# A hybrid decoder step on one core: value pages grouped between block steps, keys' first weight tile ahead of the values'

## Chip, cores and metric

The kernel runs on 1 core of one Trainium2 chip. The metric is the device time in microseconds (us). Before the change it is 896.46 us, the median of 3 runs (892.71 to 903.46).

## What is computed

One inference step over 512 prompt tokens and 8 sequences with 8 new tokens each (64 sample tokens), with model width 1024, 16 heads of 64 and a paged cache of 2048 past keys and values per sequence. A gated short-convolution layer comes first. From its output one shared set of keys, values and log-forget values is projected, and one attention layer with its own queries and gate attends to it.

```python
def _shared_kv(h, g, w_kv, f_bias, g_k):
    k, v, f = jnp.split(_rmsnorm(h, g) @ w_kv, [D_ATTN, 2 * D_ATTN], axis=-1)
    k = _rmsnorm(k.reshape(N, L, N_HEADS, HEAD_DIM), g_k)
    logf = jax.nn.log_sigmoid((f + f_bias).astype(jnp.float32))

def _fox_attend(q, fq, qpos, k, v, fk, kpos):
    s = jnp.einsum('nqhd,nkhd->nhqk', q, k) * (HEAD_DIM ** -0.5)
    s = s + (fq[..., :, None] - fk[..., None, :])      # sums of the log-forget values
    p = jax.nn.softmax(jnp.where(kpos <= qpos, s, -inf), axis=-1)
    return jnp.einsum('nhqk,nkhd->nqhd', p, v)

def _fox_layer(x, attend, g, w_in, g_q, w_out):
    q, z = jnp.split(_rmsnorm(x, g) @ w_in, 2, axis=-1)
    o = attend(_rmsnorm(q, g_q))
    return x + (o * jax.nn.silu(z)) @ w_out
```

The prompt attends to itself. The sample tokens attend to their past pages (`cache_k[page_table]`, `cache_v[page_table]`) and to the new tokens.

## The kernel before

Five engine programs are written out by hand and meet only in semaphores: SyncE (`sp`) issues nearly all transfers in one order, GpSimd (`pool`) scales weights, ScalarE (`act`), VectorE (`dve`) and TensorE (`pe`) compute. Every large product is done in three passes, high part times high part, low times high and high times low (`piece`, line 1358: six matmuls for one of the eight slices of 128 of the contraction). The high part of a weight tile is made on ScalarE, the low part on VectorE or GpSimd. There are two slots of weight tiles (`WR` raw, `WH` high, `WL` low).

The stages are the mixer loop (lines 1371 to 1380), the output projection of the first layer, eight query tiles (`query`, line 1440 on TensorE, 768 on ScalarE, 1116 on VectorE), the head loop over 8 pairs of heads (`heads`, line 1484, 805, 1147), and the merge of past and new sample scores with the last projection.

The tiles of the query stage are numbered on: 0 to 7 are queries, 8 and 9 the first values and keys of the head loop (lines 467 to 483, 607 to 610). `b_split` counts finished tiles. In the head loop keys sit in slot 1, values in slot 0, the gate in slot 1.

One turn of the head loop on TensorE, here called pair 0 to pair 7, goes:

- `project(0)`, keys: six pieces, then waits for the spread queries (`b_qc`) and for the suffix sums of this pair (`b_sfx`), one piece more, the bias products from the suffix sums (line 1547), the eighth piece.
- `past_scores(0)` and `past_scores(1)`: 128 matmuls each against past keys, which VectorE has turned in place in the page ring (`turn_keys`), with `project(1)`, values, around them.
- `project(2)`, gate: pieces 0 to 3; then a wait for ScalarE's exponentials of the past scores (`b_es`) and `block_scores(0)`; then the turns of the past probabilities with pieces 4 and 5 between.
- Sixteen value pages (line 1649, four matmuls per page), and between them, by the table `steps` (line 1633), the prompt's blocks: `block_scores`, `block_turn`, `block_out` for r = 0 to 3, and pieces 6 and 7 of the gate. A page frees its ring slot (`b_used`).

VectorE and ScalarE follow the same blocks: `block_max` and `block_divide` with `block_exp` between, and the copies `block_turned` that `block_out` waits for. Between them VectorE turns key pages 0 to 3 of the next pair, makes the low part of the next keys' weights (line 1237), and works on the gate (lines 1231 to 1243); the last product with the gate (line 1257) closes the turn.

SyncE's order in a turn (`next_turn`, line 514, and `values`, line 488): twelve page numbers are read from the page table; 32 key loads, two per ring slot, each slot after its page is used; the outputs of the pair after slot 3; the load of the next suffix sums after slot 8 (line 527); the gate's weights after slot 13; then the bias rows, the values' weights, eight value loads after `past_scores(0)`, the keys' weights, and eight value loads after `past_scores(1)`.

Ahead of the head loop TensorE does `query(6)`, the turns of the forget rows into bank T0 (lines 1472 to 1476), `query(7)`, the sums for it, and waits for VectorE's copies of these rows (`s_fnr`).

Of the kernel before, what the change touches and what calls it, by code (L numbers as in the profile page):

```python
# [23 lines left out]
F32 = mybir.dt.float32  # L24
# [3 lines left out]
ALU = mybir.AluOpType  # L28
# [3 lines left out]
P = 128  # L32
D = 1024
# [80 lines left out]
def build(nc, ctx, x_prompt, x_sample, state_conv, cache_k, cache_v, cache_logf, page_table,  # L114
# [209 lines left out]
    def _(sp):  # L324
# [106 lines left out]
        for n in range(4):  # L431
            if n >= 2:
                sp.wait_ge(b_split, n - 1)
            load_w(wqz, n * P, n % 2)

# [31 lines left out]
        for n in range(4, KT + 3):  # L467
            sp.wait_ge(b_split, n - 1 if n < KT + 2 else n)
            if n < KT:
                load_w(wqz, n * P, n % 2)  # L470
            else:
                if n < KT + 2:
                    load_w(wkv, (D, 0)[n - KT], n - KT)
                else:
                    sp.wait_ge(s_wst[0], 16 * KT)
                    load_pair_w(0, 0, 1)
            if n < KT + 1:
                load_keys(first, 5 + n)
            if n == KT:

                sp.wait_ge(b_proj, 2)
                load_keys(first, 14)
                load_keys(first, 15)
# [81 lines left out]
    def _(pool):  # L565
# [43 lines left out]
        for n in range(10):  # L609
            scale_b(n % 2, n // 2 + 1, G_B if n < KT else G_KV)  # L610
        pool.wait_ge(q_out, KT)
# [36 lines left out]
    def _(act):  # L648
# [99 lines left out]
        act.wait_ge(l_tile, NT * (NSLAB - 1))  # L748
        high_b(0, 0, first_q[0][0])
        high_b(1, 1, first_q[1][0])  # L750

# [16 lines left out]
        def query(m, s):  # L768
            pr, sa = both(C0 * s)
            act.wait_ge(b_proj, m + 1)  # L770
            act.wait_ge(q_ss, m)
            act.activation(prompt2(SQ[:, 0:SEQ]), pr, ACT.Square)
            act.activation(SQ[:, SEQ:TOK], sa, ACT.Square).then_inc(q_sq, 1)
            high_b(m + 2, s)
            act.wait_ge(q_ss, m + 1)
            act.wait_ge(q_out, m)
            act.activation(RR[:, 0:SEQ], PS[:, OP, :], ACT.Ln, bias=EPSB(P), scale=1.0 / HD)
            act.activation(RR[:, SEQ:TOK], PS[:, OS, 0:NS], ACT.Ln, bias=EPSB(P), scale=1.0 / HD).then_inc(q_ln, 1)
            act.wait_ge(q_ln, m + 1)
            act.activation(RR[:, :], RR[:, :], ACT.Exp, scale=-0.5).then_inc(q_rr, 1)  # L780
# [153 lines left out]
    def _(dve):  # L934
# [147 lines left out]
        dve.tensor_tensor(WFL[:, :, :], WFR[:, :, :], WFH[:, :, :].bitcast(F32), ALU.subtract).then_inc(s_wfl, 1)  # L1082
        low_b(0, 0, first_q[0])
        low_b(1, 1, first_q[1])

# [29 lines left out]

        def query(m, s):
            low_b(m + 2, s)
            dve.wait_ge(q_rr, m + 1)
            pr, sa = both(C0 * s)
            dve.scalar_tensor_tensor(prompt2(QF[:, bass.ds(m, 1), 0:SEQ].rearrange("p a n -> p (a n)")), pr, GQ[:, 0:1],  # L1120
                                     prompt2(RR[:, 0:SEQ]), ALU.mult, ALU.mult)
            dve.scalar_tensor_tensor(QF[:, bass.ds(m, 1), SEQ:TOK].rearrange("p a n -> p (a n)"), sa, GQ[:, 0:1],  # L1122
                                     RR[:, SEQ:TOK], ALU.mult, ALU.mult).then_inc(q_out, 1)
# [7 lines left out]
        query(KT - 2, 0)  # L1131
        dve.wait_ge(s_fn, 1)
        ch.link(dve.tensor_copy(LFN[:, 0:QB, :], PS[:, T0, 0:QB * H].rearrange("p (t h) -> p t h", h=H)))
        ch.link(dve.tensor_copy(LFN[0:NS, QB, :], PS[0:NS, T0, QB * H:NT * H]))
        dve.tensor_copy(FQN[:, :, :], PS[:, T0, 128:128 + QB * H].rearrange("p (t h) -> p t h", h=H)).then_inc(s_fnr, 1)
        for n in range(2, 4):
            turn_keys(0, n)
        query(KT - 1, 1)

# [7 lines left out]
        def heads(i, last):  # L1147
# [8 lines left out]

            for n in range(4, 8):
                turn_keys(i, n)
# [59 lines left out]
            block_max(1)  # L1218
            block_turned(0)
            if not last:  # L1220
                turn_keys(i + 1, 0)
            block_max(2)
            block_divide(1)
            block_turned(1)
            if not last:
                turn_keys(i + 1, 1)
            block_divide(2)
            block_max(3)
            pr, sa = both(D0)
            dve.wait_ge(b_zl, i + 1)  # L1230
            dve.scalar_tensor_tensor(prompt2(SZ[:, 0:SEQ]), pr, 0.0, prompt2(SZ[:, 0:SEQ]), ALU.min, ALU.subtract)
            dve.scalar_tensor_tensor(SZ[:, SEQ:TOK], sa, 0.0, SZ[:, SEQ:TOK], ALU.min, ALU.subtract).then_inc(b_zm, 1)
            block_turned(2)
            block_divide(3)
            if not last:
                dve.wait_ge(b_high, KT + 3 * i + 5)
                dve.tensor_tensor(WL[:, 1, :, :], WR[:, 1, :, :], WH[:, 1, :, :].bitcast(F32),
                                  ALU.subtract).then_inc(b_lk, 1)
                turn_keys(i + 1, 2)
            block_turned(3)  # L1240
# [3 lines left out]
            if not last:  # L1244
                turn_keys(i + 1, 3)
            assert t1[0] == 8
# [85 lines left out]
    def _(pe):  # L1332
# [107 lines left out]
        def query(m, s, weights=None):  # L1440
            pe.wait_ge(b_split, m + 1)
            pe.wait_ge(q_out, m - 1)
            for k in range(KT):
                mm = piece(s, k, C0 * s, weights)
                if k == 2:
                    if weights:
                        pe.wait_ge(s_fneg, 1)
                    pe.wait_ge(q_sq, m)
                    pe.wait_ge(q_rr, m - 1)
                    q_sum()  # L1450
# [15 lines left out]
        with pe.Fori(1, KT // 2 - 1) as j:  # L1466
            for s in range(2):
                query(2 * j + s, s)
        query(KT - 2, 0)
        pe.wait_ge(s_ft, 1)  # L1470
        pe.wait_ge(s_co, 1)
# [4 lines left out]
        mm.then_inc(s_fn, 1)  # L1476
        query(KT - 1, 1)
        pe.wait_ge(q_sq, KT)
        pe.wait_ge(q_rr, KT - 1)
        q_sum()  # L1480
        pe.wait_ge(s_fnr, 1)


        def heads(i):
# [58 lines left out]
            pe.wait_ge(b_sfx, 16 * (i + 1))  # L1543
            project(0, [KT - 2])
            for g in range(4):
                for j in range(4):
# [70 lines left out]
            rows_turned(VT)  # L1617
            project(2, [0, 1, 2, 3])

# [5 lines left out]
            for g in range(4):  # L1625
# [5 lines left out]
                if g in (1, 2):  # L1631
                    project(2, [3 + g])
            steps = {0: [(block_scores, 1)], 3: [(block_turn, 0)], 4: [(block_scores, 2)], 5: [(block_out, 0)],
                     7: [(block_turn, 1)], 8: [(block_scores, 3), (block_out, 1)], 10: [(block_turn, 2)],
                     12: [(block_out, 2)], 13: [(block_turn, 3)], 15: [(block_out, 3)]}
            for k in range(NPG):
                for step, r in steps.get(k, []):
                    step(r)
                if k in (1, 2):
                    project(2, [5 + k])  # L1640
                pe.wait_ge(b_page[k], 48 * (i + 1))
# [6 lines left out]
                for j in range(4):  # L1648
# [3 lines left out]
                                   start=(k == 0), stop=(k == NPG - 1), tile_position=(0, 32 * j))  # L1652
                mm.then_inc(b_used, 1)
            assert t0[0] == t1[0] == 8

        pe.wait_ge(s_each, 2)
        pe.wait_ge(b_split, KT + 2)
        with pe.Fori(0, NB) as i:
# [115 lines left out]
```

## Time and profile before

| | |
|---|---|
| median of 3 runs | 896.46 us (892.71 to 903.46) |
| the profiled execution | 898.2 us, of it the span of the trace 896.4 us |
| TensorE matmul busy, share of the span | 840.6 us, 94% |
| VectorE, ScalarE, GpSimd | 57%, 44%, 19% |
| mean granted TensorE clock | 0.99 |
| moved by DMA | 223.18 MB, mean 249 GB/s |

The profile is of one execution. Times of rows are counted from the start of its span. A clock of 1.00 is 2.4 GHz, 0.50 is 1.2 GHz. In the timeline a row gives start, length, engine, line, operation, output and inputs, the shape and the number of instructions that were drawn together; the bracket says how long the engine stood idle before it, and what ended that. Matmuls overlap, so the distance from start to start says more than the length.

### The profile page before, as it was taken

To read this page: it belongs to the slowest core of one execution; us is meant where nothing else is said; L and a number is where in the kernel's file an instruction comes from. 1 tells how busy PE (TensorE), PEld (TensorE's weight loads), DVE (VectorE), ACT (ScalarE), POOL (GpSimd) and SP (SyncE) were. 2 spreads that over 40 slices of the span, in tenths; PEclk is the share of its full clock that TensorE was granted. 3 is DMA by queue.
4 is the path that set the end of the run, shared out by engine and by line. 5 is a ranking of instruction groups with operands and counts; after the bars stand their busy time and mean duration, and the time that the engine had idled before them with its cause. 6 is when DMAs were issued, how large, how long until landed. Compare 5 with 4: busy or idle time off the path is not lost.

```text
span 896.4 us, 23144 instructions
## 1 busy us (share of the span) xinstructions
PE 840.6 (94%) x8644; PEld 703.0 (78%) x8644; DVE 514.8 (57%) x986; ACT 398.3 (44%) x907; POOL 166.0 (19%) x117
## 2 busy tenths in 40 slices
PE   3899999999999899899899999999999999997998
PEld 2899999999999899776575766767667676774998
DVE  4755455444644642655647758585684856847631
ACT  4455665565323444525335344452543526345210
POOL 2234323433152013120020110202001020110000
PEclk9999999999999999999799999999999999998999
DMA  7456757765363745367998999999999999994212
GB/s 218 105 181 208 231 172 228 211 209 181 109 170 94 271 148 188 94 240 282 325 346 275 383 372 338 407 316 394 348 347 409 291 402 334 373 375 141 92 48 106
DMA packets 154532, 223.18 MB, mean 249 GB/s; under 512 B 11487, under 2 KB 94096, under 8 KB 154370
## 3 DMA queue, kind: packets, MB, share of 16 engines
q1 hardware_dynamic: 153586, 220.12, 71.7%
q0 software_dynamic: 912, 2.62, 1.1%
q8 instruction: 20, 0.33, 0.1%
q14 instruction: 14, 0.11, 0.0%
HBM read 200.01 MB, written 22.69 MB: 248 GB/s over the span
## 4 chain that ended last, share of the span: by engine, by line
PE 74%; SPq 7%; DVE 6%; DMA 6%; issue 4%; ACT 2%; POOL 0%; DVEq 0%; ACTq 0%; POOLq 0%
PE psum L1364 40%; PE psum L1390 12%; PE psum L1525 8%; DMA suffix<-suffix_scratch 4%; PE psum L1334 4%; PE psum L1649 3%; SPq L423 2%; SPq L415 2%; SPq L428 1%; DMA w_raw<-in_a_w_in 1%; DVE tiny L1173 1%; PE psum L1609 1%; PE psum L1587 1%; PE psum L1533 1%; PE psum L1547 1%
## 5 line engine op out<-in xcount | busy, mean ns | idle before, releaser
L1364 PE MATMUL psum<-xn_high,w_high 128*128 128x256 f32 x992 | 227.8, 312 | 10.0 <-DMA suffix<-suffix_scratch 5.5
L1364 PE MATMUL psum<-xn_low,w_high 128*128 128x256 f32 x992 | 214.5, 298 | 0.0
L1364 PE MATMUL psum<-xn_high,w_low 128*128 128x256 f32 x992 | 214.2, 298 | 0.0
L1364 PEld LDWEIGHTS psum<-xn_high,w_high 128*128 128x128 f32 x992 | 166.4, 191 | 39.2 <-issue 36.9
L1364 PEld LDWEIGHTS psum<-xn_high,w_low 128*128 128x128 f32 x992 | 168.9, 191 | 0.0
L1364 PEld LDWEIGHTS psum<-xn_low,w_high 128*128 128x128 f32 x992 | 168.8, 191 | 0.0
L1114 DVE STREAM_TRANSPOSE page_ring<-page_ring 128x1024 f32<-128x1024 f32 x128 | 149.3, 1215 | 3.3 <-DMA page_ring<-in_cache_k 2.9
L975 DVE TENSOR_TENSOR w_low<-w_raw,w_high 128x1024 fp32r<-128x1024 f32 x32 | 43.2, 1350 | 87.3 <-ACT w_high L681 87.2
L1649 PE MATMUL psum<-page_ring,p_turned 128*32 128x256 f32 x1024 | 75.2, 388 | 0.0
L583 POOL TENSOR_TENSOR w_raw<-w_raw,gains 128x1024 f32<-128x1024 f32 x30 | 59.9, 2006 | 75.2 <-DMA w_raw<-in_a_w_in 75.2
L1525 PE MATMUL psum<-page_ring,q_current 32*32 32x512 f32 x2048 | 73.4, 613 | 0.0
L615 POOL TENSOR_TENSOR w_low<-w_raw,w_high 128x1024 fp32r<-128x1024 f32 x15 | 35.8, 2388 | 192.3 <-ACT w_high L821 159.5
L681 ACT ACTIVATE w_high<-w_raw 128x1024 fp32r<-128x1024 f32 x32 | 33.9, 1060 | 52.6 <-PE psum L1364 26.9
L1525 PEld LDWEIGHTS psum<-page_ring,q_current 32*32 32x32 f32 x2048 | 34.2, 104 | 27.4 <-issue 18.1
L710 ACT ACTIVATE w_stage<-w_stage,gains 128x128 f32<-128x128 f32 x176 | 53.7, 391 | 0.0
L1649 PEld LDWEIGHTS psum<-page_ring,p_turned 128*32 128x32 f32 x1024 | 23.4, 108 | 20.6 <-issue 13.4
L607 POOL TENSOR_TENSOR w_raw<-w_raw,gains 128x1024 f32<-128x1024 f32 x10 | 18.9, 1897 | 83.6 <-DMA w_raw<-in_b_w_in 72.6
L797 ACT ACTIVATE q_current<-queries 32x64 f32 (+1 forms) x128 | 32.5, 254 | 4.0 <-DVE queries L1122 1.0
L627 POOL COPY q_t<-queries 128x512 f32 x7 | 4.3, 611 | 156.2 <-PE psum L1591 156.2
L1155 DVE COPY probs_t<-psum 128x512 f32<-128x512 f32 (+3 forms) x32 | 15.4, 481 | 26.6 <-PE psum L1334 26.6
L818 ACT ACTIVATE squares<-psum 128x512 f32<-128x512 f32 x8 | 4.8, 597 | 57.6 <-DVE k_t L1163 57.6
L855 ACT ACTIVATE probs_odd<-probs_odd,tiny 128x384 f32<-128x384 f32 (+1 forms) x32 | 16.0, 501 | 31.2 <-DVE tiny L1196 31.2
(252 smaller groups left out, 1471.8 us busy)
## 6 DMA issues: line engine op xcount, KB each, us to landing
page_ring<-in_cache_k SPq DMA_DIRECT2D x256, 256.0 KB, 5.5
page_ring<-in_cache_v SPq DMA_DIRECT2D x128, 512.0 KB, 8.6
w_raw<-in_a_w_in SPq DMA_DIRECT2D x32, 512.0 KB, 4.5
w_scratch<-w_stage SPq DMA_DIRECT2D x22, 512.0 KB, 5.1
w_raw<-w_scratch SPq DMA_DIRECT2D x22, 512.0 KB, 9.9
w_stage<-in_kv_w SPq DMA_DIRECT2D x14, 512.0 KB, 5.5
w_stage<-in_b_w_in SPq DMA_DIRECT2D x8, 512.0 KB, 6.1
w_raw<-in_a_w_out SPq DMA_DIRECT2D x4, 1024.0 KB, 5.2
```

Source lines behind the costliest of these rows:

```text
L583: pool.tensor_tensor(WR[:, q % 2, :, :], WR[:, q % 2, :, :], gain(G_A), ALU.mult).then_inc(a_scaled, 1)
L615: return pool.tensor_tensor(WL[:, slot, :, :], WR[:, slot, :, :], WH[:, slot, :, :].bitcast(F32), ALU.subtract)
L681: act.activation(WH[:, slot, :, :], WR[:, slot, :, :], ACT.Copy).then_inc(a_high, 1)
L710: scaled = act.activation(STG[q][:, k, :], STG[q][:, k, :], ACT.Copy, scale=GAIN[:, g:g + 1])
L797: act.activation(QC[32 * g:32 * g + 32, :, :].rearrange("p j (m c) -> p j m c", m=2)[:, :, :, base:base + NQ], src.rearrange("p (m j) q -> ...
L975: dve.tensor_tensor(WL[:, slot, :, :], WR[:, slot, :, :], WH[:, slot, :, :].bitcast(F32), ALU.subtract).then_inc(a_split, 1)
L1114: dve.transpose(ring[:, n, :], ring[:, n, :]).then_inc(b_turned, 1)
L1334: return pe.transpose(out, src, CT[0:r, C_ID:C_ID + r])
L1364: mm = pe.matmul(PS[:, bank + h, 0:c.stop - c.start], w[:, k, :], x[:, k, c], start=(k == 0 and n == 0), stop=(k == KT - 1 and n == 2))
L1390: mm = pe.matmul(PS[0:r, bank, 0:SLAB], x[:, k, toks(t)], wp[:, k, :], start=(k == 0 and p == 0), stop=(k == KT - 1 and p == 2))
L1525: mm = pe.matmul(PS[32 * j:32 * j + 32, T0 + g, :].rearrange("p (n k) -> p n k", k=32), QC[32 * g:32 * g + 32, j, 64 * h + 32 * a:64 * h + ...
L1649: mm = pe.matmul(PS[32 * j:32 * j + 32, OS, 0:4 * HD].rearrange("p (a n) -> p a n", a=2), PTS[:, k, 32 * j:32 * j + 32], ring[:, k, :].rea ...
```

## The change

The value pages go between the block steps in groups (2, 2, 3, 4, 2, 3) instead of one or two at a time, `block_out(3)` comes after the last page, and five pieces of the gate come ahead of `block_scores(0)` instead of four. VectorE divides a block before it takes the next maximum, makes the low part of the keys' weights early, turns one key page between the blocks and two at the end (0 to 2 in place of 0 to 3), so that the next turn begins with pages 3 to 7. Ahead of the loop the slots of all ten weight tiles change places, tile 8 is the keys and tile 9 the values, the forget rows are turned after the last query, and the wait for their copies moves to the bias products.

```diff
@@ SyncE
-            load_w(wqz, n * P, n % 2)
+            load_w(wqz, n * P, 1 - n % 2)
...
         for n in range(4, KT + 3):
-            sp.wait_ge(b_split, n - 1 if n < KT + 2 else n)
+            sp.wait_ge(b_split, n - 1)
             if n < KT:
-                load_w(wqz, n * P, n % 2)
+                load_w(wqz, n * P, 1 - n % 2)
             else:
                 if n < KT + 2:
-                    load_w(wkv, (D, 0)[n - KT], n - KT)
+                    load_w(wkv, (0, D)[n - KT], 1 - n % 2)
@@ GpSimd and ScalarE: scale_b and high_b with slot 1 - n % 2 likewise
...
@@ VectorE
-        def query(m, s):
-            low_b(m + 2, s)
+        def query(m, s, between=None):
+            low_b(m + 2, 1 - s)
+            if between:
+                between()
             dve.wait_ge(q_rr, m + 1)
...
         query(KT - 2, 0)
-        dve.wait_ge(s_fn, 1)
...
-        for n in range(2, 4):
-            turn_keys(0, n)
-        query(KT - 1, 1)
+        def forget_rows():
+            dve.wait_ge(s_fn, 1)
...
+        turn_keys(0, 2)
+        query(KT - 1, 1, forget_rows)
...
-            for n in range(4, 8):
+            for n in range(3, 8):
                 turn_keys(i, n)
...
             block_divide(0)
             block_max(1)
             block_turned(0)
+            block_divide(1)
+            block_max(2)
+            if not last:
+                dve.wait_ge(b_high, KT + 3 * i + 5)
+                dve.tensor_tensor(WL[:, 1, :, :], WR[:, 1, :, :], WH[:, 1, :, :].bitcast(F32),
+                                  ALU.subtract).then_inc(b_lk, 1)
+            block_turned(1)
+            block_divide(2)
+            block_max(3)
             if not last:
                 turn_keys(i + 1, 0)
-            block_max(2)
-            block_divide(1)
-            block_turned(1)
-            if not last:
-                turn_keys(i + 1, 1)
-            block_divide(2)
-            block_max(3)
+            block_turned(2)
+            block_divide(3)
             pr, sa = both(D0)
             dve.wait_ge(b_zl, i + 1)
...
-            block_turned(2)
-            block_divide(3)
-            if not last:
-                dve.wait_ge(b_high, KT + 3 * i + 5)
-                dve.tensor_tensor(WL[:, 1, :, :], WR[:, 1, :, :], WH[:, 1, :, :].bitcast(F32),
-                                  ALU.subtract).then_inc(b_lk, 1)
-                turn_keys(i + 1, 2)
             block_turned(3)
...
             if not last:
-                turn_keys(i + 1, 3)
+                for n in range(1, 3):
+                    turn_keys(i + 1, n)
@@ TensorE
-                mm = piece(s, k, C0 * s, weights)
+                mm = piece(1 - s, k, C0 * s, weights)
...
         query(KT - 2, 0)
+        query(KT - 1, 1)
+
         pe.wait_ge(s_ft, 1)
...
         mm.then_inc(s_fn, 1)
-        query(KT - 1, 1)
         pe.wait_ge(q_sq, KT)
         pe.wait_ge(q_rr, KT - 1)
         q_sum()
-        pe.wait_ge(s_fnr, 1)
...
             project(0, [KT - 2])
+            pe.wait_ge(s_fnr, 1)
...
-            project(2, [0, 1, 2, 3])
+            project(2, [0, 1, 2, 3, 4])
...
-                    project(2, [3 + g])
-            steps = {0: [(block_scores, 1)], 3: [(block_turn, 0)], 4: [(block_scores, 2)], 5: [(block_out, 0)],
-                     7: [(block_turn, 1)], 8: [(block_scores, 3), (block_out, 1)], 10: [(block_turn, 2)],
-                     12: [(block_out, 2)], 13: [(block_turn, 3)], 15: [(block_out, 3)]}
-            for k in range(NPG):
-                for step, r in steps.get(k, []):
-                    step(r)
-                if k in (1, 2):
-                    project(2, [5 + k])
+                    project(2, [4 + g])
+
+            def page(k):
                 pe.wait_ge(b_page[k], 48 * (i + 1))
...
+            block_scores(1)
+            page(0)
+            page(1)
+            block_turn(0)
+            project(2, [7])
+            page(2)
+            page(3)
+            block_scores(2)
+            block_out(0)
+            for k in range(4, 7):
+                page(k)
+            block_turn(1)
+            block_scores(3)
+            block_out(1)
+            for k in range(7, 11):
+                page(k)
+            block_turn(2)
+            for k in range(11, 13):
+                page(k)
+            block_out(2)
+            block_turn(3)
+            for k in range(13, NPG):
+                page(k)
+            block_out(3)
...
-        pe.wait_ge(b_split, KT + 2)
+        pe.wait_ge(b_split, KT + 1)
+        pe.wait_ge(q_out, KT - 1)
         with pe.Fori(0, NB) as i:
```

## Rows read from the trace of the kernel before

**Rows 1.** Page, part 4: chain that ended last, by line.

```profile
PE psum L1364 40%; PE psum L1390 12%; PE psum L1525 8%; DMA suffix<-suffix_scratch 4%; PE psum L1334 4%; PE psum L1649 3%; SPq L423 2%; SPq L415 2%; SPq L428 1%; DMA w_raw<-in_a_w_in 1%; DVE tiny L1173 1%; PE psum L1609 1%; PE psum L1587 1%; PE psum L1533 1%; PE psum L1547 1%
```

**Rows 2.** Waits of TensorE: us in total, times, longest.

```profile
PE psum L1364 <- DMA suffix<-suffix_scratch: 5.5, 5, 3.0
...
PE psum L1334 <- DVE probs_odd L1204: 2.3, 2, 1.2
```

**Rows 3.** Waits of SyncE's queue from 376 to 800 us, line 423.

```profile
SPq L423 <- PE psum L1649: 0.9, 1, 0.9
```

**Rows 4.** SyncE's timeline, four pairs; last line: suffix loads, six pairs.

```profile
400.39 5.03 SPq L428 DMA_DIRECT2D page_ring<-in_cache_v  x8
...
430.86 0.34 SPq L402 DMA_DIRECT2D suffix<-suffix_scratch  x1
...
462.93 5.01 SPq L428 DMA_DIRECT2D page_ring<-in_cache_v  x8
...
572.60 3.66 SPq L428 DMA_DIRECT2D page_ring<-in_cache_v  x8
...
600.08 0.34 SPq L402 DMA_DIRECT2D suffix<-suffix_scratch  x1
...
626.43 3.65 SPq L428 DMA_DIRECT2D page_ring<-in_cache_v  x8
...
DMA to landing us min/median/max: 6.1/6.8/7.6
```

**Rows 5.** TensorE's timeline: a wait at 290, and products needing the suffix.

```profile
292.88 1.09 PE L1334 MATMUL psum<-constants,x_scaled_odd 128*128 128x128 f32 x8 [2.09 <-DVE x_scaled_odd L954]
...
438.60 0.82 PE L1364 MATMUL psum<-xn_high,w_high 128*128 128x256 f32 x2 [2.99 <-DMA suffix<-suffix_scratch]
...
606.41 0.50 PE L1364 MATMUL psum<-xn_high,w_high 128*128 128x256 f32 x2
...
716.25 0.50 PE L1364 MATMUL psum<-xn_high,w_high 128*128 128x256 f32 x2 [1.20 <-DMA suffix<-suffix_scratch]
```

**Rows 6.** Stretches: busy time by engine, then granted clock, DMA share, GB/s.

```profile
292.00:294.00 2.00, 1.12 (x10) 1.13 (x11) 1.86 (x7) 0.00 (x0) 0.27 (x1) 1.00 0.00 0
438.00:440.00 2.00, 1.40 (x6) 1.43 (x6) 0.00 (x0) 0.00 (x0) 0.00 (x0) 0.50 1.06 388
```

**Rows 7.** TensorE's timeline, pair 3 among the pages.

```profile
577.25 0.92 PE L1587 MATMUL psum<-k_t,q_t 64*128 64x384 f32 x4 [0.78 <-ACT sample_scores L844]
...
583.21 0.64 PE L1649 MATMUL psum<-page_ring,p_turned 128*32 128x256 f32 x8
583.78 0.53 PE L1364 MATMUL psum<-xn_high,w_high 128*128 128x256 f32 x2
...
590.95 1.07 PE L1649 MATMUL psum<-page_ring,p_turned 128*32 128x256 f32 x16
591.95 0.88 PE L1334 MATMUL psum<-constants,probs_odd 128*128 128x128 f32 x6
...
600.53 0.44 PE L1609 MATMUL psum<-probs_t,v_rows 128*64 128x128 f32 x4 [0.44 <-DVE probs_t L1155]
```

**Rows 8.** VectorE's timeline, end of pair 3, start of pair 4.

```profile
598.97 1.24 DVE L1114 STREAM_TRANSPOSE page_ring<-page_ring 128x1024 f32<-128x1024 f32 x1
...
609.44 0.75 DVE L1162 TENSOR_SCALAR k_t<-psum,gains 128x512 f32<-128x512 f32 x1 [2.08 <-PE psum L1364]
```

**Rows 9.** TensorE's timeline ahead of the head loop.

```profile
362.23 0.45 PE L1334 MATMUL psum<-constants,f_log 16*128 16x16 f32 x5
...
362.87 0.53 PE L1364 MATMUL psum<-xn_high,w_high 128*128 128x256 f32 x2
...
374.04 0.50 PE L1364 MATMUL psum<-xn_high,w_high 128*128 128x256 f32 x2 [1.28 <-DVE w_low L1059]
...
380.32 0.50 PE L1364 MATMUL psum<-xn_high,w_high 128*128 128x256 f32 x2 [1.25 <-ACT q_current L797]
```

**Rows 10.** ScalarE's timeline, pair 7.

```profile
816.22 0.28 ACT L812 ACTIVATE probs_t<-psum 128x128 f32<-128x128 f32 x1 [1.68 <-PE psum L1334]
```

More of the change, by code:

```diff
@@ L609, in _ @@
         for n in range(10):
-            scale_b(n % 2, n // 2 + 1, G_B if n < KT else G_KV)
+            scale_b(1 - n % 2, n // 2 + 1, G_B if n < KT else G_KV)
         pool.wait_ge(q_out, KT)
@@ L748, in _ @@
         act.wait_ge(l_tile, NT * (NSLAB - 1))
-        high_b(0, 0, first_q[0][0])
-        high_b(1, 1, first_q[1][0])
+        high_b(0, 1, first_q[0][0])
+        high_b(1, 0, first_q[1][0])
         act.preload_act_table_set("sqrt_and_friends")
@@ L773, in query @@
             act.activation(SQ[:, SEQ:TOK], sa, ACT.Square).then_inc(q_sq, 1)
-            high_b(m + 2, s)
+            high_b(m + 2, 1 - s)
             act.wait_ge(q_ss, m + 1)
@@ L1082, in _ @@
         dve.tensor_tensor(WFL[:, :, :], WFR[:, :, :], WFH[:, :, :].bitcast(F32), ALU.subtract).then_inc(s_wfl, 1)
-        low_b(0, 0, first_q[0])
-        low_b(1, 1, first_q[1])
+        low_b(0, 1, first_q[0])
+        low_b(1, 0, first_q[1])
         dve.wait_ge(s_wst[0], 16 * KT)
@@ L1131, in _ @@
         query(KT - 2, 0)
-        dve.wait_ge(s_fn, 1)
-        ch.link(dve.tensor_copy(LFN[:, 0:QB, :], PS[:, T0, 0:QB * H].rearrange("p (t h) -> p t h", h=H)))
-        ch.link(dve.tensor_copy(LFN[0:NS, QB, :], PS[0:NS, T0, QB * H:NT * H]))
-        dve.tensor_copy(FQN[:, :, :], PS[:, T0, 128:128 + QB * H].rearrange("p (t h) -> p t h", h=H)).then_inc(s_fnr, 1)
-        for n in range(2, 4):
-            turn_keys(0, n)
-        query(KT - 1, 1)
+        def forget_rows():
+            dve.wait_ge(s_fn, 1)
+            ch.link(dve.tensor_copy(LFN[:, 0:QB, :], PS[:, T0, 0:QB * H].rearrange("p (t h) -> p t h", h=H)))
+            ch.link(dve.tensor_copy(LFN[0:NS, QB, :], PS[0:NS, T0, QB * H:NT * H]))
+            dve.tensor_copy(FQN[:, :, :],
+                            PS[:, T0, 128:128 + QB * H].rearrange("p (t h) -> p t h", h=H)).then_inc(s_fnr, 1)
+        turn_keys(0, 2)
+        query(KT - 1, 1, forget_rows)
         dve.wait_ge(s_ck, 16 * KT)
```

## The prediction

> **What bounds the kernel now.** I read the views from the end backwards. The chain of work that ended last shows TensorE almost everywhere, but also a transfer, the suffix sums, with 4%, and SyncE's queue [rows 1]. So the head loop, whose matmuls look packed, has a second track. TensorE's waits say where the two meet: 5.5 us on the suffix in five waits, and 2.3 us on VectorE's divisions in two [rows 2].
>
> The second track is SyncE. It issues transfers one after another, and its waits show that a value page still in use held back a key load only once, for 0.9 us [rows 3]. Its own list for pair 3 runs from the second half of the values at 572.60 to the suffix at 600.08: 27.5 us. In pair 0, where those eight values alone took 5.03 us, it is 430.86 - 400.39 = 30.5 us. The suffix lands 6.1 to 7.6 us after its issue [rows 4]. This stretch starts with the end of `past_scores(1)`, which `values` waits for. So one pair is a ring: SyncE 27.5, landing 6.1 to 7.6, then TensorE from the suffix to the end of the next `past_scores(1)`, 626.43 - 606.41 = 20.0 us [rows 4, 5]. That makes 53.6 to 55.1 us, whatever TensorE does in the other part of the pair. TensorE's own way through the other part, from the end of `past_scores(1)` to the first product that needs the suffix, is 606.41 - 572.60 = 33.8 us in pair 3, which shows no wait there [rows 4, 5]. SyncE's 27.5 and a landing of 6.1 to 7.6 are 33.6 to 35.1. Today the two tracks are nearly level in all but pair 0, where TensorE waited 2.99 us [rows 5].
>
> What followed that wait matters. The granted clock was 0.50 (1.2 GHz) from 438 to 440 [rows 6], and from the suffix to the end of `past_scores(1)` it took 462.93 - 438.60 = 24.3 us in place of 20.0: one such fall costs 4.3 us [rows 4, 5]. After a wait of 2.09 us, long before the loop, the clock stood at 1.00 [rows 5, 6].
>
> **The change part by part.** *Pages in groups, five gate pieces first (lines 1618 to 1653).* One page alone takes 583.78 - 583.21 = 0.57 us to the next start, two together 591.95 - 590.95 = 1.00, so a page costs 0.43 and each group 0.14 on top [rows 7]. Twelve groups become six: -0.84. The steps between (turn, scores, out, a gate piece) now more often stand next to each other. No row shows that price alone; I bound it by nothing and by the same 0.14 each, six times, 0 to 0.84, and take 0.34, nearer to nothing, as steps of different shapes still follow each other. The fifth gate piece goes into the 0.78 us that TensorE waits for ScalarE's exponentials ahead of `block_scores(0)`: -0.78, and nothing at worst. The last group, 13 to 15 (3 x 0.43), stands between `block_turn(3)` and `block_out(3)`, where 0.44 us were waited: -0.44 [rows 7]. In all 0.84 + 0.34 + 0.78 + 0.44 = 2.4 us less TensorE time per pair. From below, if grouping buys nothing, 1.2; from above 2.9. The first page ends as early as before, as the fifth piece fills a wait and the next two only take each other's places, so SyncE gets no earlier start from it.
>
> *VectorE's order.* The low part of the keys' weights moves up, one transpose (1.24) stays between the blocks in place of three, and the copy for `block_out(3)`, which stood right behind one, is early. Worked out step by step, the tightest place is `block_out(1)`, which has only `block_scores(3)` between its turn and itself: 0 to 0.3 us late, and 0.4 us like the old wait if VectorE comes late [rows 7]. One transpose more stands at the loop's head. VectorE waited 2.08 us for the keys there, so it costs nothing, and 1.24 without that cover [rows 8].
>
> *First weight tiles.* The keys' tile is made one step earlier. Its load, scaling and two halves only change slots, SyncE's queue has the same loads, and the first gate tile may be loaded one split sooner. The 1.28 us that TensorE waited for the values' low part go. The forget-gate turns (362.87 - 362.23 = 0.64) move behind `query(KT - 1)`, into the wait for the squares, so the last query and with it the spread of the queries on ScalarE come 0.6 us earlier. But that spread is what TensorE waits for next, 1.25 us before 380.32 [rows 9]. The six pieces ahead of it start 1.28 + 0.64 = 1.9 us sooner, the spread 0.6: the wait grows to 2.6 us in one piece at least. Matmul ends are modelled, and the sums before may let the pieces start up to 0.7 sooner still: 2.6 to 3.2, I take 3.1. The new waits on `s_fnr` and `q_out` are met before TensorE gets there (three small copies of VectorE, behind the low part of the last tile); the bias products of pair 0 stand behind the first, and late it would cost what it is late. SyncE's two stores of log-forget rows wait for the same copies, and behind them nothing is due before `past_scores(0)`.
>
> *Sum.* Without the clock: -0.6 at the start; in the loop only what TensorE was the later track, -0.3 for the two pairs without a wait; in the last pair, where no suffix follows, the end hangs on ScalarE's copy after `block_turn(3)` (it waited 1.68 us for it [rows 10]), which comes 1.9 us earlier, the 2.4 less what lies behind that turn. In all -2.8. The rest, 2.4 us in each of seven pairs, turns into waits for the suffix: pair 0 from 2.99 to over 5, pair 5 from 1.20 to 3.6 [rows 5]. The other three share the remaining 1.3 us: pairs 2 and 4 come to 2.7 to 3.1, and pair 1 to some 3.7, as a stall of 1.1 on VectorE's division (behind a transpose that waited for its page and now stands later) goes as well [rows 2]. The two pairs without a wait come to 2.3. By the nearest rows 2.99 fell and 2.09 did not [rows 5, 6]. Pair 0 fell already. Over 2.99 lie the start, pairs 1 and 5, and I count one of pairs 2 and 4: four new falls, 4 x 4.3 = +17.2. Bounds: none to seven, 0 to +30. Net +14.4 on the profiled execution's own 898.2 us (its span of 896.4 and 1.8 around it): 912.6. It lay 1.7 above the median of the runs shown, 896.46, so 911.
>
> **Rivals.** *The waits come, the clock holds.* For it: a wait of 2.09 us did not lower it. Against it: 2.99 us did, and I expect four at or above that. Then only -2.8 is left: 896.5 - 2.8 = 893.7.
>
> *The gain comes through.* SyncE would have to reach the suffix sooner, or the suffix not wait in its queue; SyncE's queue, free of waits for pages and still 27.5 us long, speaks against it [rows 3, 4]. If it were so, 8 x 2.4 = 19 us go: 877. This is the case on the other side, and it decides at the suffix's issue: much earlier than 27 us after the end of `past_scores(1)`. By the Trainium skill, DMA: Bandwidth & Descriptors, section Issuing engines are not separate DMA queues, the sequencer's time to start a transfer is usually small beside the transfer itself, which would favour this case; the trace disagrees for this queue, where 27.5 us of issuing stand beside a landing of 6.1 to 7.6 [rows 4].
>
> *New waits among the blocks.* If VectorE's new order makes two steps late by 0.4 to 0.6 us, the gain per pair falls to about 1.4, the waits for the suffix to 1.3 to 2.7, and only the start and one pair fall: 896.5 + 8.6 - 2 = 903. For it speaks the thin margin at `block_out(1)`; against it, that the divisions are ready one page group ahead.
>
> **Numbers.** Forecast 0.55, clock holds 0.22, new waits 0.16, gain through 0.07. About 1% is what a measurement of this kernel can tell from no change. Of the forecast nearly all is slower by over 1% (above 905.4), of new waits a quarter: 0.58. Faster (below 887.5) is most of the gain coming through: 0.06. The rest, 0.36, is within 1%. The likeliest case alone spans three to six new falls, 906 to 920; the range for 8 in 10 goes down to the first rival and up to nearly seven: 891 to 923.
>
> **What would show it.** Right: a group of two pages takes 1.00 and one of four about 1.9; TensorE reaches the product that needs the suffix 31.4 us after `past_scores(1)` in place of 33.8, and then waits 2 to 4 us in nearly every pair; the suffix is still issued about 27.5 us after `past_scores(1)`; the granted clock is 0.50 for several us in four or so more places, and a pair with a fall takes about 58 us in place of 54; the wait before the spread of the queries is near 3 us. Wrong: the suffix issued earlier, a clock of 1.00 throughout, or new waits inside the page stretch.

## The result and the profile after

The changed kernel takes 921.14 us (median of 4 runs, 916.45 to 924.36) beside 898.65 us for the kernel before in the same comparison (892.71 to 903.46). The ratio is 1.029 with a 95% interval of 1.025 to 1.034: slower by 2.9% (the two medians alone, 22.5 us apart, give 2.5%), where 1.6% (911 beside 896.5) was forecast. The time lies just above the 906 to 920 of the likeliest case. The profiled execution took 924.36 us, its span is 922.5 us against 896.4, and the mean granted clock is 0.963 against 0.99.

TensorE's waits after the change; each row gives us in total, times, and the longest:

```profile
PE psum L1368 <- DMA suffix<-suffix_scratch: 29.8, 7, 5.3
...
PE psum L1368 <- ACT q_current L798: 2.8, 1, 2.8
...
PE psum L1338 <- DVE probs L1210: 0.3, 1, 0.3
PE psum L1614 <- ACT probs_t L813: 0.2, 1, 0.2
```

The suffix goes from 5.5 us in five waits [rows 2] to 29.8 in seven. The 2.3 us on VectorE's divisions [rows 2] and the 0.78 and 0.44 ahead of `block_scores(0)` and `block_out(3)` [rows 7] are gone, and what is new among the blocks is 0.3 + 0.2 us. So TensorE's part of the change works; in the loop, the waits have moved to one place. TensorE's timeline shows them, with the page groups of pair 2 between them:

```profile
381.61 0.51 PE L1368 MATMUL psum<-xn_high,w_high 128*128 128x256 f32 x2 [2.77 <-ACT q_current L798]
...
439.94 0.55 PE L1368 MATMUL psum<-xn_high,w_high 128*128 128x256 f32 x1 [5.32 <-DMA suffix<-suffix_scratch]
...
499.60 0.82 PE L1368 MATMUL psum<-xn_high,w_high 128*128 128x256 f32 x2 [4.41 <-DMA suffix<-suffix_scratch]
...
533.30 1.07 PE L1648 MATMUL psum<-page_ring,p_turned 128*32 128x256 f32 x16
534.30 1.09 PE L1338 MATMUL psum<-constants,probs 128*128 128x128 f32 x8
...
542.85 1.93 PE L1648 MATMUL psum<-page_ring,p_turned 128*32 128x256 f32 x32
544.72 0.66 PE L1338 MATMUL psum<-constants,probs 128*128 128x128 f32 x4
...
558.38 0.82 PE L1368 MATMUL psum<-xn_high,w_high 128*128 128x256 f32 x2 [4.25 <-DMA suffix<-suffix_scratch]
...
618.35 0.51 PE L1368 MATMUL psum<-xn_high,w_high 128*128 128x256 f32 x2 [4.27 <-DMA suffix<-suffix_scratch]
...
678.10 0.82 PE L1368 MATMUL psum<-xn_high,w_high 128*128 128x256 f32 x2 [5.23 <-DMA suffix<-suffix_scratch]
...
737.80 0.50 PE L1368 MATMUL psum<-xn_high,w_high 128*128 128x256 f32 x2 [4.16 <-DMA suffix<-suffix_scratch]
...
794.52 0.50 PE L1368 MATMUL psum<-xn_high,w_high 128*128 128x256 f32 x2 [2.17 <-DMA suffix<-suffix_scratch]
```

A group of two pages takes 534.30 - 533.30 = 1.00 us to the next start, one of four 544.72 - 542.85 = 1.87. The start wait is 2.77, and the loop's are 2.17 to 5.32. SyncE's timeline, which starts each pair at the second half of the values and gives the other track:

```profile
403.19 4.75 SPq L428 DMA_DIRECT2D page_ring<-in_cache_v  x8
...
522.69 4.83 SPq L428 DMA_DIRECT2D page_ring<-in_cache_v  x8
...
582.64 4.84 SPq L428 DMA_DIRECT2D page_ring<-in_cache_v  x8
595.99 6.80 SPq L423 DMA_DIRECT2D page_ring<-in_cache_k  x8
...
611.61 0.34 SPq L402 DMA_DIRECT2D suffix<-suffix_scratch  x1
...
641.43 4.57 SPq L428 DMA_DIRECT2D page_ring<-in_cache_v  x8
...
760.91 4.04 SPq L428 DMA_DIRECT2D page_ring<-in_cache_v  x8
```

From the values at 522.69 TensorE reaches the product that needs the suffix at 558.38 - 4.25 = 554.13: 31.4 us, in place of 33.8 [rows 4, 5]. Between 582.64 and 611.61 lie 29.0 us of SyncE, in place of 27.5 [rows 4]. Over the first six pairs this stretch was 28.3 to 29.2. The eight value issues at its head explain most of the excess: 4.84 us in place of 3.66. The time from the suffix's issue to its landing was a little longer too (6.1/6.8/7.6 before [rows 4]):

```profile
DMA to landing us min/median/max: 6.6/6.9/8.1
```

Last, the granted clock (the column after the five engines' busy times) in stretches at the end of each of the eight waits, the start first:

```profile
383.60:386.80 3.20, 3.20 (x42) 1.86 (x39) 1.40 (x3) 0.43 (x1) 0.00 (x0) 0.50 0.02 5
...
438.20:448.20 10.00, 8.26 (x89) 4.57 (x93) 2.88 (x4) 0.89 (x3) 0.00 (x0) 0.50 1.05 371
499.70:506.20 6.50, 6.50 (x60) 3.68 (x61) 1.22 (x3) 0.25 (x1) 0.00 (x0) 0.50 1.05 390
557.70:567.70 10.00, 9.32 (x104) 5.09 (x115) 3.94 (x5) 1.77 (x3) 0.48 (x1) 0.50 1.05 388
619.10:625.70 6.60, 6.60 (x74) 3.13 (x88) 2.52 (x4) 0.71 (x2) 0.00 (x0) 0.50 1.05 391
677.10:687.10 10.00, 9.01 (x94) 4.83 (x96) 3.62 (x5) 1.77 (x3) 0.20 (x1) 0.50 1.05 390
738.60:745.20 6.60, 6.60 (x73) 3.13 (x88) 2.59 (x4) 0.71 (x2) 0.00 (x0) 0.50 1.05 391
796.60:799.80 3.20, 3.20 (x38) 1.75 (x39) 1.52 (x3) 0.46 (x1) 0.00 (x0) 0.50 1.05 387
```

Every wait has its stretch at 1.2 GHz, for 3.2 to 10 us, called a fall here; the loop of before had one. The three of 10 us begin before their waits have ended (at 439.94, 558.38 and 678.10): there the clock was down already when the work came. From the suffix to the next second values the pair that starts at 558.38 takes 582.64 - 558.38 = 24.3 us, the one at 618.35 takes 641.43 - 618.35 = 23.1, in place of 20.0 [rows 4, 5]: a fall of 10 us costs 4.3, one of 6.5 costs 3.1. The start's, of 3.2, costs 1.5 (worked out below).

Where did the 922.5 - 896.4 = 26.1 us come from? The kernel before starts the second values of pair 6 here:

```profile
736.32 3.65 SPq L428 DMA_DIRECT2D page_ring<-in_cache_v  x8
```

From pair 0 to pair 6 that is 736.32 - 400.39 = 335.9 us before [rows 4] and 760.91 - 403.19 = 357.7 after: 21.8 us of the 26.1. Five new falls, two long and three short in the stretches above, make 2 x 4.3 + 3 x 3.1 = 17.9 of it. Of the remaining 3.9, SyncE's longer stretches make 3.3: the six of them were 172.8 us in all, in place of 169.5. A pair like pair 3 grew by 1.5; the first two had been long before as well. Ahead of pair 0 lie 403.19 - 400.39 = 2.8 us, of which 2.1 had come before the two kernels' starts differ (the last sums of squares ahead of the new order begin at 349.75 and 351.88). Most of these 2.1 are a fall at 295 to 298, in work that is the same in both kernels, so they belong to this execution and not to the change; the row stands below. Behind pair 6 lie 1.5, the fall of the last pair among them.

### The profile page after: what moved, and what is told of

Read it like the earlier page. It is cut to its first block, busy times and chain, and to the rows that moved or that the text cites. A ratio compares the mean times of both kernels' runs of the same rounds, so it can differ in the third digit from the quotient of the medians.

```text
span 922.5 us, 23144 instructions
## 1 busy us (share of the span) xinstructions
PE 851.9 (92%) x8644; PEld 718.6 (78%) x8644; DVE 518.8 (56%) x986; ACT 397.9 (43%) x907; POOL 166.9 (18%) x117
## 4 chain that ended last, share of the span: by engine, by line
PE 70%; SPq 12%; DMA 7%; issue 4%; DVE 4%; ACT 2%; POOL 0%; ACTq 0%; DVEq 0%; POOLq 0%
PE psum L1368 39%; PE psum L1394 11%; PE psum L1529 9%; DMA suffix<-suffix_scratch 5%; SPq L423 5%; SPq L415 3%; PE psum L1338 3%; PE psum L1648 2%; SPq L428 2%; PE psum L1552 1%; DMA w_raw<-in_a_w_in 1%; PE psum L1537 1%; PE psum L1442 1%; PE psum L1614 1%; PE psum L1592 1%
## 5 line engine op out<-in xcount | busy, mean ns | idle before, releaser
L1368 PE MATMUL psum<-xn_high,w_high 128*128 128x256 f32 x992 | 230.4, 315 | 34.6 <-DMA suffix<-suffix_scratch 29.8
L1368 PE MATMUL psum<-xn_high,w_low 128*128 128x256 f32 x992 | 217.1, 302 | 0.0
L1368 PEld LDWEIGHTS psum<-xn_high,w_high 128*128 128x128 f32 x992 | 168.9, 194 | 57.3 <-issue 55.1
L1368 PEld LDWEIGHTS psum<-xn_high,w_low 128*128 128x128 f32 x992 | 171.6, 194 | 0.0
L1368 PEld LDWEIGHTS psum<-xn_low,w_high 128*128 128x128 f32 x992 | 171.5, 194 | 0.0
L1529 PE MATMUL psum<-page_ring,q_current 32*32 32x512 f32 x2048 | 81.4, 678 | 0.0
L1648 PE MATMUL psum<-page_ring,p_turned 128*32 128x256 f32 x1024 | 65.2, 384 | 0.0
L1648 PEld LDWEIGHTS psum<-page_ring,p_turned 128*32 128x32 f32 x1024 | 28.4, 109 | 21.2 <-issue 6.7
L1168 DVE TENSOR_SCALAR k_t<-psum,gains 128x512 f32<-128x512 f32 x8 | 6.0, 751 | 44.3 <-PE psum L1368 44.3
L845 ACT ACTIVATE sample_scores<-psum,tiny 128x512 f32<-128x512 f32 x32 | 21.5, 685 | 15.3 <-DVE tiny L1181 15.3
```

The lines of the kernel that those rows point to most:

```text
L1368: mm = pe.matmul(PS[:, bank + h, 0:c.stop - c.start], w[:, k, :], x[:, k, c], start=(k == 0 and n == 0), stop=(k == KT - 1 and n == 2))
L1529: mm = pe.matmul(PS[32 * j:32 * j + 32, T0 + g, :].rearrange("p (n k) -> p n k", k=32), QC[32 * g:32 * g + 32, j, 64 * h + 32 * a:64 * h + ...
L1648: mm = pe.matmul(PS[32 * j:32 * j + 32, OS, 0:4 * HD].rearrange("p (a n) -> p a n", a=2), PTS[:, k, 32 * j:32 * j + 32], ring[:, k, :].rea ...
```

## The experiments

**The loop without the start (e1).** The loop of the change with the start of before:

```diff
-            load_w(wqz, n * P, 1 - n % 2)
+            load_w(wqz, n * P, n % 2)
...
-        query(KT - 1, 1, forget_rows)
+        query(KT - 1, 1)
```

> The change's head loop with the start of the kernel before (weight tiles in their old slots, values' tile first, forget rows turned ahead of the last query). Ring theory (TensorE's saved time turns into a wait for the suffix that SyncE's queue sets, the wait lowers the clock): the loop behaves as in the changed kernel, six or seven falls, waits of 4 to 5 us; only the fall ahead of the loop goes: 915 to 921 us. Start theory (the new order of the first weight tiles costs the time): back to 895 to 901. Order theory (the new order in the loop costs the time by itself, the clock is a by-product): 915 to 921 too.

Measured: 917.4 us, ratio 1.022 (1.016 to 1.028). The suffix is waited for as in the changed kernel, here 28.0 us in seven waits of 2.5 to 5.5, and the clock fell at all seven:

```profile
PE psum L1365 <- DMA suffix<-suffix_scratch: 28.0, 7, 5.5
```

So nearly all the loss sits in the loop. The 3.7 us less than the changed kernel are the start, at most.

**The same waits, filled (e2).** The changed kernel with 18 products that compute nothing ahead of the wait for the suffix:

```diff
+            for n in range(18):
+                pe.matmul(PS[:, T0, 0:HALF], WH[:, 1, n % KT, :], XH[:, n % KT, 0:HALF], start=True, stop=True)
             pe.wait_ge(b_sfx, 16 * (i + 1))
```

> The changed kernel with 18 extra products (128x256, result not used, some 2.4 us at full clock) ahead of the wait for the suffix, so that TensorE has work in most of that wait. Ring theory: the waits fall to 0 to 2 us in all but the first pair, the granted clock stays at 1.00 in most pairs, and the time goes back to 895 to 904 although work was added; SyncE's stretch from past_scores(1) to the suffix goes back to 27.5 us if the slow clock is what lengthened it, and stays at 28.3 to 29 if the new order does. Order theory: no faster than the changed kernel, 918 to 935.

Measured: 903.03 us, ratio 1.006 (1.002 to 1.009). Work was added, and the kernel became 18 us faster than the changed one. TensorE's waits in it:

```profile
PE psum L1368 <- DMA suffix<-suffix_scratch: 10.5, 7, 4.0
```

SyncE's timeline, pair 2, from the second values to the suffix:

```profile
519.70 3.66 SPq L428 DMA_DIRECT2D page_ring<-in_cache_v  x8
...
547.33 0.38 SPq L402 DMA_DIRECT2D suffix<-suffix_scratch  x1
```

The stretch behind the end of that pair's wait, with the granted clock at 1.00:

```profile
554.00:560.00 6.00, 6.00 (x128) 3.65 (x130) 3.27 (x5) 0.71 (x2) 0.00 (x0) 1.00 1.06 391
```

The low clock is therefore a cause and no companion: nothing was taken from TensorE's work, its waits were filled, and only pair 0, with a wait of 4.0 that the filling left, still fell within the loop. And SyncE's stretch is back at 547.33 - 519.70 = 27.6 us with value issues of 3.66: the longer issues of the changed kernel came with its low clock. How much of the 18 us is this shorter stretch, 1.3 us in pair 2, and how much the faster products, the run doesn't separate.

**The suffix first (e3, e4).** SyncE issues the suffix ahead of the first key page, not behind the ninth; e3 in the changed kernel, e4 in the kernel before:

```diff
-                if n == 8:
+                if n == 0:
...
                     load_suffix(i + 1)
```

(with these lines ahead of `load_keys`).

> The changed kernel with the load of the next suffix sums issued ahead of the first key load of the pair in place of after the ninth slot. Ring theory: the suffix has landed before TensorE comes, no wait for it, no fall in the loop, and a pair takes TensorE's own 31.4 + 20.0 = 51.4 us in place of 54: 868 to 880 us, faster than both kernels; next late would be the key pages. Order theory: 912 to 924. In between, if the key loads, half a us later each, become the bound: about 897.

> The kernel before with the same early suffix load. Ring theory: the 5.5 us of waits and one fall (4.3 us) go, and TensorE's own 33.8 + 20.0 = 53.8 us a pair is left: 885 to 891. If the suffix is no bound there: 894 to 900.

Measured: e3 891.77 us, ratio 0.995 (0.992 to 0.998), where 868 to 880 was expected; e4 895.1 us, ratio 0.997 (0.993 to 1.001), where 885 to 891 was. With the suffix early, the changed kernel no longer waits for it and is 0.5% below the kernel before, but another wait stands behind. TensorE's waits in e3:

```profile
PE psum L1368 <- DVE page_ring L1115: 12.8, 7, 3.9
```

One of them in TensorE's timeline:

```profile
548.64 0.54 PE L1368 MATMUL psum<-xn_high,w_high 128*128 128x256 f32 x2 [1.48 <-DVE page_ring L1115]
```

The stretches of that wait and behind it, the granted clock in the third column from the end:

```profile
547.20:548.60 1.40, 0.00 (x0) 0.00 (x0) 1.39 (x2) 0.00 (x0) 0.00 (x0) 1.00 1.05 394
550.20:553.20 3.00, 3.00 (x67) 1.25 (x37) 3.00 (x5) 0.71 (x2) 0.00 (x0) 0.50 1.06 393
```

TensorE now waits 1.48 us in six pairs for VectorE's transposes of the first eight pages: the change left five of them to the loop's head in place of four, and they are next late (that the fifth page makes the wait is read from the order of the code, not tested by itself). The clock falls even behind that wait, for over 3 us in five of the six; in the sixth it held. In e4 the next late thing is another one: TensorE waits 9.7 us in seven for VectorE's division, which stands behind the transposes between the blocks. With the change's VectorE order, in e3, 0.3 us of that wait is left; without it the early suffix gains the kernel before next to nothing.

**The suffix later, without the change (e5).** The kernel before, with the suffix two key pages later:

```diff
-                if n == 8:
+                if n == 10:
```

> The kernel before with one edit: SyncE issues the suffix after the key pages of slot 10 instead of slot 8, two pages (some 2 us) later; nothing of the change is in it. Theory (the suffix comes from SyncE's serial stretch and TensorE's clock falls at a wait of more than about 2 us): waits for the suffix of 1.5 to 4 us in six or seven pairs, low clock behind four or more of them that the kernel before does not have, and 908 us (902 to 918), so that a kernel without the change shows the loss of the change. Rival (the loss of the change is in its order of TensorE's and VectorE's work): the waits grow by some 2 us in seven pairs at most where they exist, the clock stays, and the time is under 903 us.

Measured: 940.38 us, ratio 1.050 (1.046 to 1.054). The direction is the theory's, the size is far outside its band. TensorE's waits:

```profile
PE psum L1364 <- DMA suffix<-suffix_scratch: 25.9, 7, 4.3
```

A stretch behind the wait of pair 2, which was 4.12 us long:

```profile
562.00:566.00 4.00, 4.00 (x38) 2.05 (x46) 0.65 (x1) 0.00 (x0) 0.00 (x0) 0.50 1.04 394
```

All seven waits, 2.9 to 4.3 us long, fell, where I had counted four or more. So two page loads of SyncE, with TensorE's work untouched, cost a kernel without the change 940.4 - 897.9 = 42 us: 25.9 - 5.5 = 20 us of waits [rows 2], and six new falls. From the suffix to the next second values pair 1 took 21.5 us, pairs 2 to 4 23.1 and pair 5 23.9, in place of 20.0, so five of the falls cost 1.5 + 3 x 3.1 + 3.9 = 14.7. The rest, with the sixth fall, isn't taken apart. It is the loss of the change, without the change, in one edit.

**The start alone (e6).** The start of the change with the loop of before, the reverse of e1:

> The start of the change alone (the keys' weight tile ahead of the values', the forget rows' copies behind the last query), with the loop of before. Theory (the start costs by the wait of some 2.8 us for the current queries and the fall of the clock behind it): one wait of 2.5 to 3 us at 379 to 382, low clock for some 3.4 us behind it, and 900 us (897 to 904) beside some 897 for the kernel before. Rival (the start does what my forecast of it said, 0.6 us less, and the fall is bought with the shorter preparation): 894 to 897 us. In both the loop's waits for the suffix stay as before, 5 to 8 us in all.

Measured: 899.65 us, ratio 1.000 (0.997 to 1.004). The wait is there, 2.73 us, ending at 381.06, and the clock is low in a stretch behind it:

```profile
383.00:386.00 3.00, 3.00 (x42) 1.91 (x39) 0.94 (x3) 0.00 (x0) 0.00 (x0) 0.50 0.02 5
```

What the fall costs and what the shorter preparation gives cancel within the measurement. The time lies in the theory's band, but with this interval the rival's 0.6 us of gain isn't excluded. Nor is it quite the loop of before: the suffix was waited for 8.8 us in seven, where 5 to 8 was expected, and the clock fell once more, behind 1.41 us in pair 4.

**Without the 1.48 us waits (e7, e8).** From e3, once with 13 products that compute nothing ahead of the wait for the transposes (e7), once with the wait moved behind four of the six products of the keys' eighth piece (e8; the expectation calls it a gate piece):

```diff
+            pe.wait_ge(b_gf, i)
+            pe.wait_ge(b_sot, i)
+            for n in range(13):
+                pe.matmul(PS[:, OP, 0:HALF], WH[:, 1, n % KT, :], XH[:, n % KT, 0:HALF], start=True, stop=True)
             pe.wait_ge(b_turned, NPG * i + 8)
```

```diff
-            pe.wait_ge(b_turned, NPG * i + 8)
-            project(0, [KT - 1])
+            project(0, [KT - 1], (b_turned, NPG * i + 8))
```

> The changed kernel with the suffix transfer first among the key pages (as in e3), and with 13 extra 128x256 products, some 1.45 us, ahead of the wait for VectorE's transposes, into a bank that is rewritten later; they compute nothing that is used. Theory (what is left of the loss in e3 is the clock that falls behind its waits of 1.48 us): no wait over 0.5 us there, no low clock in the loop but in the first pair, and 879 us (873 to 884). Rival (the waits of 1.48 us cost only themselves and the low stretches behind them slow work that has slack): 889 to 893 us, as e3.

> The changed kernel with the suffix transfer first among the key pages (as in e3), and the wait for VectorE's transposes moved behind the first four of the six products of the last gate piece, some 0.7 us of work. Theory (clock): the wait falls from 1.48 to some 0.75 us, the clock holds in most pairs, and the time is 877 us (871 to 884), more than the 7 x 0.7 = 5 us that the shorter waits alone give. Rival (the clock behind the waits costs nothing, or still falls at 0.75 us): 885 to 888 us.

Measured: e7 884.89 us, ratio 0.988 (0.984 to 0.991); e8 882.89 us, ratio 0.985 (0.981 to 0.988). In e7 TensorE is busy throughout the turn from pair 1 to pair 2, and the clock stays up in that stretch:

```profile
540.00:553.00 13.00, 13.00 (x202) 9.72 (x201) 11.85 (x13) 2.90 (x11) 0.00 (x0) 1.00 1.04 387
```

In e8 TensorE's waits, and one of them in its timeline, are half as long:

```profile
PE psum L1370 <- DVE page_ring L1115: 6.6, 7, 2.1
...
548.32 0.54 PE L1370 MATMUL psum<-xn_high,w_low 128*128 128x256 f32 x2 [0.75 <-DVE page_ring L1115]
```

e7 only fills the wait, so its 891.77 - 884.89 = 6.9 us are the clock alone: five falls behind 1.48 us, and pair 0's behind 3.9, which e7 doesn't have either. I had expected 12, and the time lies just above the theory's band. SyncE's timeline of e3 prices one such fall:

```profile
513.96 3.65 SPq L428 DMA_DIRECT2D page_ring<-in_cache_v  x8
...
568.26 3.65 SPq L428 DMA_DIRECT2D page_ring<-in_cache_v  x8
...
621.03 3.66 SPq L428 DMA_DIRECT2D page_ring<-in_cache_v  x8
```

The pair with the fall took 568.26 - 513.96 = 54.3 us, the next, the one in which the clock held behind the same wait, 621.03 - 568.26 = 52.8: 1.5 us for a fall. e8 gains 8.9, more than the 12.8 - 6.6 = 6.2 by which the waits shrank, and behind them only pair 0 still fell.

**The suffix two pages earlier (e9).** The changed kernel, the mirror of e5:

```diff
-                if n == 8:
+                if n == 6:
```

> The changed kernel with the suffix transfer behind the key pages of slot 6 instead of slot 8, some 2.2 us earlier in SyncE's stretch. Theory (the loop is a ring in which SyncE's stretch and TensorE's stretch race; a wait pulls the clock down, and with a held clock SyncE's eight value issues take 3.66 us again): the waits for the suffix in the loop shrink from 4 to 5 us to under 1.2 us but for pairs 0 and 1, the value issues take 3.65 to 3.75 us, low clock behind at most three waits, and 891 us (884 to 899), some 30 us below the changed kernel for 7 x 2.2 = 15 us of earlier suffix. Rival (only the wait itself counts, the low clock is slack): 921 - 15 = 906 us or more (903 to 910), with value issues of 4.3 us and over as in the changed kernel.

Measured: 890.0 us, ratio 0.991 (0.988 to 0.994). TensorE's waits:

```profile
PE psum L1368 <- DMA suffix<-suffix_scratch: 6.4, 5, 2.9
...
PE psum L1368 <- DVE page_ring L1115: 4.6, 6, 1.3
```

SyncE's timeline, pair 2:

```profile
513.76 3.66 SPq L428 DMA_DIRECT2D page_ring<-in_cache_v  x8
...
539.14 0.34 SPq L402 DMA_DIRECT2D suffix<-suffix_scratch  x1
```

An edit that brings the suffix two page loads forward gives the changed kernel 31 us, twice the 7 x 2.2 = 15 that the transfer comes earlier. The stretch is 539.14 - 513.76 = 25.4 us, shorter by the two pages (2.2) and by the value issues (4.8 to 3.66); the rival's 906 is out. Low clock stood behind three waits of the loop, pair 0's of 2.9 and two of 1.34 and 1.20 on the transposes. Pair 3 waited 1.52 for the suffix, more than the 1.2 expected, and its clock held.

**The best of both (e10).** e8 with the start of the kernel before:

> The kernel of e8 (loop of the change, suffix first, split wait) with the start of the kernel before. Theory (the new start costs by the fall of the clock behind its 2.7 us wait, as the 3.7 us between e1 and the changed kernel suggest): no low clock at 375 to 390, and 879.5 us (876 to 882). Rival (the start is worth nothing either way, as e6 measured): 883 us (881.5 to 886).

Measured: 880.73 us, ratio 0.981 (0.975 to 0.987). No clock falls at the start any more, and only pair 0 falls in the loop. The stretch around the start's wait, which is 1.22 us here:

```profile
375.00:390.00 15.00, 13.78 (x201) 9.82 (x200) 13.15 (x17) 6.11 (x21) 3.01 (x2) 1.00 0.41 128
```

The time lies in the theory's band. This is the fastest kernel of the study: 18 us below the kernel before and 40 below the changed one. Beside e8 the start makes 2.2 us; the intervals of the two overlap.

## Why the prediction was off

**What held.** TensorE's gain was 2.4 us per pair (31.4 in place of 33.8) as summed, with groups of 1.00 and 1.87 us; that it fits so closely is partly luck, as 0.34 of it was picked between 0 and 0.84. It did not come through, since the suffix ended each pair. No wait of more than 0.3 us appeared among the blocks. The start wait was 2.77 (forecast 3.1), and up to the keys' seventh piece, which waits for the spread queries, the new start saved 0.8 us against 0.6 forecast (from the sum of squares at 349.75 to 380.32 before, from 351.88 to 381.61 after); then its fall took 1.5 (400.39 - 380.32 = 20.1 us to the second values before, 403.19 - 381.61 = 21.6 after).

**What failed.** The term "four new falls, 4 x 4.3 = +17.2" was mis-sized, above all in its count. I took 2.99 (fell) and 2.09 (did not) [rows 5, 6] as ends between which a wait decides, and put three of the loop's seven waits on the safe side. After the change the start and all seven waits of the loop fell: seven new ones beside pair 0's, even the one of 2.17. The count of the upper bound came, its +30 did not, since not every fall costs 4.3: 1.5 at the start, 3.1 in three pairs, 4.3 in two, and for the last pair 1.5 as an estimate, from the start's stretch of the same length. That makes 20.9.

The row that I took for the safe end was no bound. The same wait, in work that is the same in both kernels, was 2.29 us in the profile of the changed kernel, and the clock fell:

```profile
293.51 1.10 PE L1338 MATMUL psum<-constants,x_scaled_odd 128*128 128x128 f32 x8 [2.29 <-DVE x_scaled_odd L955]
...
295.00:298.00 3.00, 3.00 (x16) 3.00 (x15) 1.56 (x2) 2.00 (x4) 0.00 (x0) 0.50 0.34 119
```

In the twelve profiles of this case that wait lasted 2.09 to 2.39 us, and the clock fell at it in nine of them; it held at 2.09 (before), 2.29 (e1) and 2.39 (e5). So the row showed one outcome of a wait that mostly falls. e3 likewise fell behind 1.48 us in five pairs of six, and held in the sixth behind the same 1.48.

**What was missing.** I kept SyncE's stretch at 27.5 us, though the value issues of the first two pairs already took 5.03 and 5.01 [rows 4]. It became 28.3 to 29.2, 3.3 us in all, and the suffix landed up to 8.1 us after its issue, where 7.6 was my upper end. So the waits were 4.2 to 5.3, the last one 2.17, where 2.3 to 3.7 (pair 0 over 5) were forecast. Of the 8 us between the 22.5 measured and the 14.4 forecast, the falls make 20.9 - 17.2 = 3.7 and SyncE's stretch 3.3, by the rows of the profiled execution.

Why the issues lengthen stays open. In e2 and e9, where TensorE's clock mostly held, they took 3.65 to 3.74 us from pair 1 on, so in the changed kernel the longer ones went along with the low clock. But the low clock by itself doesn't explain them: in e1, where all seven waits fell as well, they took 3.65 to 4.33 from pair 2 on and the stretch 27.4 to 28.3, and e4 had one of 4.58 in a pair at a clock of 1.00. e1's last three waits were 4.1 to 4.3 even so, as the suffix came 7.3 to 8.3 us after its issue. That a wait lengthens the next one by way of the clock is therefore not shown.

Of the rivals, "the clock holds" fell with the changed kernel's own rows of 0.50; e2, where the waits are filled and the clock held in all but pair 0, gives 903. "New waits among the blocks" fell too: they are 0.3 + 0.2 us. "The gain comes through" is right about the work and wrong about this kernel: it comes through when the suffix is issued early and the next wait is shortened, 898 to 883 in e8, most of the 19 us that the rival priced. The Trainium skill, DMA: Bandwidth & Descriptors, section Issuing engines are not separate DMA queues, takes the time to start a transfer for usually small beside the transfer. For this transfer the trace agrees: the issue took 0.34 us and the product that waited for it came 6.7 us later (611.61 to 618.35). The prediction held that sentence against the whole 27.5 us of SyncE's list, which is another thing, and not all of it is issuing: of the 29.0 us in the changed kernel, 8.5 lie between the last value issue and the first key load (582.64 + 4.84 to 595.99), where SyncE reads page numbers. Moving the transfer within this list took the kernel from 921 to 890 (e9). The Trainium skill, TensorE: Matmul & The Clock Gate, section HAM oscillation, describes a matmul loop that waits for a transfer in every tile and runs each tile's first products at the low clock; all seven pairs of the changed kernel's trace that wait for the suffix agree.

## What to carry to other kernels

Before work is taken out of the engine that looks busiest, find the other track of the loop's ring: a saving on one side becomes a wait on the other, and on TensorE a wait costs itself and the slow products behind it, so a saving can come out as a loss. Price waits of 2 us and more in such a loop as if each one fell, not by the one row that did not, and look for the transfer's place in its queue first: two page loads earlier made the changed kernel 31 us faster, two later made the kernel before 42 us slower.

## What the runs showed of the hardware

The clock fell behind waits of 1.48 us in five pairs of six (e3), of 1.41 (e6) and 1.20 (e9), and stayed up behind one of 1.52 (e9), 1.75 (e2), 2.09 (before [rows 5, 6]) and 2.39 (e5), so the length of a wait alone didn't decide, and the "about 2 us" of e5's expectation was no bound. The stretches at 1.2 GHz that are shown lasted 3.2 to 10 us, and the same products from the suffix to the end of the past scores took 20.0, 21.5, 23.1 or 24.3 us by them. Eight value issues of SyncE took 3.65 to 3.74 us in e2 and e9 from pair 1 on, and 4.04 to 4.89 in the changed kernel.
